# Down weights of a gated network: split into high and low part by GpSimd's transfers and a negation, in place of two conversions

## The chip, the core and the metric

The kernel runs on one core of a Trainium2 chip. The metric is the device time of one execution in microseconds (us); the number quoted is the median of several runs. A profiled execution shows each instruction, wait and transfer of one such run.

## What is computed

Two transformer blocks on 256 rows of width 2048, in float32. The change lies in the last part of the second block, a gated network whose inner width is 5632:

```python
h = rms_norm_2(x, ln_ffn_pre[l])
y = (jax.nn.silu(h @ w_gate[l]) * (h @ w_up[l])) @ w_down[l]
x = x + rms_norm_2(y, ln_ffn_post[l])
```

## The kernel before

Every matrix product is made of three matmuls in a reduced float32 form (F32R): each operand is split into a high part (the value rounded to F32R) and a low part (the value less the high part), and high x high, high x low and low x high are summed in PSUM. The activations are the stationary operand, the weights the moving one, 512 columns at a time.

**Weights.** SyncE loads them in chunks of 1 MiB (512 rows by 512 columns, 128 partitions x 4 rows of 2 KB) into a ring of four slots, `raw` (`load`, line 378). A chunk is two "halves". For each half ScalarE converts raw to `whi` (`hi`, line 637, the CAST at line 628), VectorE subtracts, `wlo` = raw - whi (`lo`, line 1540, the instruction at line 1548), and TensorE runs 12 matmuls of 512 columns (`half`, lines 2588 to 2590). `whi` and `wlo` have four places each, so a conversion waits until TensorE has used the half four before it (`pe_half`), a subtraction waits for its conversion (`hi_done`), TensorE for the subtraction (`lo_done`), and a load for the subtractions that emptied its slot.

**The gated network** has 11 groups of 512 inner columns. A group of the loop is, on TensorE: four down tiles of the group two behind in the loading order (two halves each, `ffn_downs`, into ps_b), the gate tile of a later group (eight halves, into ps_a), eight transposes of the product's rows (`u_transposes`), the up tile (eight halves, ps_a). ScalarE applies silu to the gate rows (`gate_rows`), VectorE multiplies with the up rows (`up_rows`), splits the transposed product into `uhi` and `ulo`, and adds each down tile into `ybuf` (`down_add`, line 2044). The groups are loops on each engine (`Fori`), nine iterations on ScalarE; what lies before and behind is written out. The order on an engine is the order in which its code is written; engines meet in semaphores alone. The last group's down tiles are done by blocks of 128 rows, so that the closing norm of the first block runs beside the second.

**GpSimd's queue.** Transfers that GpSimd issues are few: input rows (`load_rows`, line 1440, four of 128 x 2 rows of 2 KB) and transposed input (`load_flat`, line 1445, four of 128 rows of 4 KB). Its last stands before the gated network. The program is built with a scratch space for this queue that is set in the constructor:

```python
nc = _bacc.Bacc("TRN2", target_bir_lowering=False, num_devices=1, dynamic_dma_scratch_size=1024)
```

Of the kernel before, what the change touches and what calls it, by code (L numbers as in the profile page):

```python
# [112 lines left out]
def hybrid_blocks_kernel(nc, a, c_base, c_bands, out):  # L113
    es = ExitStack()
    with es:
# [46 lines left out]
        whi_last = sb("whi_last", [P, 4, 2, NT], F32R, at=spots["xhi"])  # L162
        wlo_last = sb("wlo_last", [P, 4, 2, NT], F32R, at=spots["xlo"])
# [4 lines left out]
        uhi2 = sb("uhi2", [P, 4, S], F32R, at=proj_at + 32768)  # L168
        ulo2 = sb("ulo2", [P, 4, S], F32R, at=proj_at + 36864)
# [81 lines left out]
        junk3 = sb("junk3", [P, D], at=base_at + 4 * C_MASK + 8192)  # L251
        assert place[0] <= nc.sbuf_usable_end, place[0]
# [76 lines left out]
        silu_done, relu_done = sem("silu_done"), sem("relu_done")  # L329
        stored = sem("stored")  # L330
# [6 lines left out]
        for name, tiles, chunks in (("memkv", 2, 4), ("in1", 2, 4), ("in1b", T1 - 1, 4), ("wout", 4, 4),  # L337
                                    ("mlp", 16, 8), ("in2", T2 - 1, 4), ("in2b", 2, 4), ("br", 8, 2),
                                    ("mixo", 4, 4), ("xk", 1, 4), ("xq", 1, 4), ("xv", 1, 4), ("xo", 4, 1), ("ffn", 11, 12)):
# [37 lines left out]
        def _(sp):  # L377
# [108 lines left out]
            def ffn_in(c, g, i=None):  # L486
                for n, w in enumerate((a["w_gate_2"][0], a["w_up_2"][0])):
                    for k in range(4):
                        cols = slice(g * NT, (g + 1) * NT) if i is None else bass.ds(i * NT + g * NT, NT)
                        load(c + 4 * n + k, w[k * CK * P:(k + 1) * CK * P, cols].rearrange("(k p) n -> p k n", p=P),  # L490
                             i=i, chunks=12)

            ng = D_FF2 // NT
            wd = a["w_down_2"][0]
            ffn_in(c0, 0)
            ffn_in(c0 + 8, 1)
            with sp.Fori(0, ng - 2) as i:
                mlp_down(c0 + 16, 0, wd, i, 12)
                ffn_in(c0 + 20, 2, i)
            mlp_down(c0 + 12 * ng - 8, ng - 2, wd)  # L500
            mlp_down(c0 + 12 * ng - 4, ng - 1, wd)
# [116 lines left out]
        def _(act):  # L618
# [747 lines left out]
            act.wait_ge(post_done, 16)  # L1366
            load_post_gain("ln_ffn_post_2")
# [8 lines left out]
            def gate_rows(g, i=None):  # L1376

                more = 0 if i is None else i
                q = q0 + 8 if g == 0 else q0 + 24 + 24 * (g - 1)
                act.wait_ge(pe_half, q + more * 24)  # L1380
# [22 lines left out]
            k0 = 32 + 24 * (ng - 2)  # L1403

            def last_hi(k):

                q, c = q0 + k0 + 8 + k, c0 + (k0 + 8 + k) // 2
                act.wait_ge(w_loaded[c % SLOTS], 16 * (loads_before(c) + 1))
                act.wait_ge(pe_half, q0 + k0 if k < 4 else q - 7)
                to = whi_last[:, k] if k < 4 else whi[:, q % 4]  # L1410
                copy(to, raw[:, c % SLOTS, 2 * (k % 2):2 * (k % 2) + 2]).then_inc(hi_done, 1)

            for k in range(8):
                hi(q0 + k0 + k, chunk=c0 + (k0 + k) // 2)
            last_hi(0)
            turned_hi(ng - 1, to=uhi2, ps=ps_a[:, 0:1024])
            for k in range(1, 8):
                last_hi(k)
# [17 lines left out]
        def _(pool):  # L1436
# [89 lines left out]
            load_flat(2, "mem_2_t")  # L1526

        @block.vector
        def _(dve):  # L1530
# [502 lines left out]
            def down_add(dst, t, q, i=None, per=16, first=False, n0=0, banks=2, scale=None):  # L2033

                dve.wait_ge(pe_half, q + (0 if i is None else i * per))
# [415 lines left out]
            def up_rows(g, i=None):  # L2451

                more = 0 if i is None else i
                q = q0 + 16 if g == 0 else q0 + 32 + 24 * (g - 1)
                dve.wait_ge(pe_half, q + more * 24)
# [12 lines left out]
            for k in range(24):  # L2468
                lo(q0 + 32 + k, chunk=c0 + 16 + k // 2)
                if k == 2:  # L2470
                    up_rows(1)
                if k in (4, 6, 8, 10):
                    down_add(ybuf, k // 2 - 2, q0 + 32 + k - 2, first=True, banks=4)
                if k == 18:
                    group_lo(1)
            with dve.Fori(1, ng - 2) as i:
                for k in range(24):
                    lo(q0 + 32 + k, i, 24, chunk=c0 + 16 + k // 2)
                    if k == 2:
                        up_rows(1, i)  # L2480
                    if k in (4, 6, 8, 10):
                        t = k // 2 - 2
                        down_add(ybuf, t, q0 + 32 + k - 2, i, 24, n0=dbase + t - 3, banks=4)
                    if k == 18:
                        group_lo(1, i)
            k0 = 32 + 24 * (ng - 2)

            def last_lo(k):

                q, c = q0 + k0 + 8 + k, c0 + (k0 + 8 + k) // 2  # L2490
                dve.wait_ge(hi_done, q + 1)
                to, x = (wlo_last[:, k], whi_last[:, k]) if k < 4 else (wlo[:, q % 4], whi[:, q % 4])
                V.tensor_tensor(to, raw[:, c % SLOTS, 2 * (k % 2):2 * (k % 2) + 2], x.bitcast(F32), ALU.subtract).then_inc(lo_done, 1)
# [37 lines left out]
            for k in range(16):  # L2531
                if k < 8:
                    lo(q0 + k0 + k, chunk=c0 + (k0 + k) // 2)
                else:
# [829 lines left out]
```

## Time and profile before

| | us |
|---|---|
| median of 3 runs (2469.64 to 2471.33) | 2469.87 |
| span of the profiled execution | 2466.3 |
| TensorE busy in it | 2455.9 |
| VectorE busy | 1546.9 |
| ScalarE busy | 1257.5 |
| GpSimd busy | 67.0 |

The profiled execution's span runs from its first to its last instruction; the measured time has a few us more around it. Busy time is the time in which an engine ran an instruction; waits and the issuing of transfers are not in it. PE is TensorE, PEld its weight loads, ACT is ScalarE, DVE is VectorE, POOL is GpSimd, SP is SyncE. A matmul's duration in the rows overlaps the next one's; the pace is read from their starts. "L628" is line 628 of the kernel.

### The profile page before, as it was taken

The numbers are of one execution on the slowest core, as the hardware profiler recorded it, in microseconds if no ns is written. First come the engines' busy times: TensorE is split into PE (matmuls) and PEld (weight loads), VectorE is DVE, ScalarE is ACT, GpSimd is POOL, SyncE is SP. The second block draws the span as 40 slices with busy tenths as digits, with TensorE's granted clock in tenths as the row PEclk, the third lists the DMA queues.
The fourth block names the chain that finished last, engine by engine and source line by source line (L and its number), as shares of the span: only waits on it lengthen the run. The fifth ranks groups of instructions, "written<-read, shape, count | busy, mean of one in ns | idle before, by whom it ended". The sixth has DMA issues, their size and how long they took to land.

```text
span 2466.3 us, 34456 instructions
## 1 busy us (share of the span) xinstructions
PE 2455.9 (100%) x13457; PEld 2192.8 (89%) x13457; DVE 1546.9 (63%) x2012; ACT 1257.5 (51%) x1728; POOL 67.0 (3%) x57
## 2 busy tenths in 40 slices
PE   9999999999999999999999999999999999999998
PEld 8888988999999999998888888888888888888887
DVE  7675475665656565666555767666755555555557
ACT  7675554644444444455444545566744444444444
POOL 1022120000000000000000000000000000000000
PEclk9999999999999999999999999999999999999999
DMA  9755656666666666666654446675565666566663
GB/s 327 230 173 160 213 188 205 187 202 192 203 190 207 198 204 194 197 204 222 220 172 137 155 124 226 242 249 189 172 216 197 200 204 198 195 202 204 196 197 135
DMA packets 244974, 488.84 MB, mean 198 GB/s; under 512 B 8016, under 2 KB 17776, under 8 KB 244112
## 3 DMA queue, kind: packets, MB, share of 16 engines
q1 hardware_dynamic: 240704, 470.09, 58.5%
q0 software_dynamic: 3312, 13.92, 1.6%
q10 hardware_dynamic: 864, 3.55, 0.4%
q8 instruction: 63, 1.03, 0.2%
q14 instruction: 31, 0.25, 0.0%
HBM read 485.43 MB, written 2.10 MB: 198 GB/s over the span
## 4 chain that ended last, share of the span: by engine, by line
PE 99%; DVE 1%; DMA 0%; ACT 0%; SPq 0%; issue 0%; DVEq 0%
PE ps_a L2588 21%; PE ps_a L2589 21%; PE ps_a L2590 21%; PE ps_b L2589 5%; PE ps_b L2588 5%; PE ps_b L2590 5%; PE ps_b L2603 2%; PE ps_a L2604 2%; PE ps_b L2602 2%; PE ps_a L2602 2%; PE ps_b L2604 2%; PE ps_a L2603 2%; PE ps_b L2643 1%; PE ps_b L2684 1%; PE ps_b L2967 0%; PE ps_b L2894 0%
## 5 line engine op out<-in xcount | busy, mean ns | idle before, releaser
L1548 DVE TENSOR_TENSOR wlo<-raw,whi 128x1024 fp32r<-128x1024 f32 (+2 forms) x881 | 1065.7, 1216 | 751.4 <-ACT whi L628 749.5
L628 ACT CAST whi<-raw 128x1024 fp32r<-128x1024 f32 (+3 forms) x889 | 912.7, 1032 | 1021.4 <-PE ps_a L2590 645.6
L2588 PE MATMUL ps_a<-whi,xhi 128*128 128x512 f32 (+2 forms) x1900 | 715.3, 376 | 0.0
L2590 PE MATMUL ps_a<-whi,xlo 128*128 128x512 f32 (+2 forms) x1900 | 708.3, 373 | 0.0
L2589 PE MATMUL ps_a<-wlo,xhi 128*128 128x512 f32 (+2 forms) x1900 | 708.3, 373 | 0.0
L2588 PEld LDWEIGHTS ps_a<-whi,xhi 128*128 128x128 f32 x1900 | 359.8, 189 | 49.6 <-issue 4.0
L2590 PEld LDWEIGHTS ps_a<-whi,xlo 128*128 128x128 f32 x1900 | 359.8, 189 | 46.9
L2589 PEld LDWEIGHTS ps_a<-wlo,xhi 128*128 128x128 f32 x1900 | 360.0, 189 | 45.1
L2602 PE MATMUL ps_a<-x2hi,whi 128*128 128x256 f32 x480 | 132.3, 276 | 0.0
L2604 PE MATMUL ps_b<-x2hi,wlo 128*128 128x256 f32 x480 | 132.3, 276 | 0.0
L2603 PE MATMUL ps_b<-x2lo,whi 128*128 128x256 f32 x480 | 132.3, 276 | 0.0
L2603 PE MATMUL ps_a<-x2lo,whi 128*128 128x256 f32 x480 | 132.2, 275 | 0.0
L2604 PE MATMUL ps_a<-x2hi,wlo 128*128 128x256 f32 x480 | 132.2, 275 | 0.0
L2602 PE MATMUL ps_b<-x2hi,whi 128*128 128x256 f32 x480 | 132.1, 275 | 0.0
L2588 PE MATMUL ps_b<-whi,uhi 128*128 128x512 f32 x320 | 121.5, 380 | 0.0
L2589 PE MATMUL ps_b<-wlo,uhi 128*128 128x512 f32 x320 | 121.4, 379 | 0.0
L2590 PE MATMUL ps_b<-whi,ulo 128*128 128x512 f32 x320 | 121.4, 379 | 0.0
L2588 PE MATMUL ps_a<-whi,muhi 128*128 128x512 f32 x272 | 103.4, 380 | 0.0
L2590 PE MATMUL ps_a<-whi,mulo 128*128 128x512 f32 x272 | 103.2, 379 | 0.0
L2589 PE MATMUL ps_a<-wlo,muhi 128*128 128x512 f32 x272 | 103.2, 379 | 0.0
L2603 PEld LDWEIGHTS ps_a<-x2lo,whi 128*128 128x128 f32 x480 | 92.2, 192 | 0.4
L2602 PEld LDWEIGHTS ps_a<-x2hi,whi 128*128 128x128 f32 x480 | 92.1, 192 | 0.4
(468 smaller groups left out, 3086.6 us busy)
## 6 DMA issues: line engine op xcount, KB each, us to landing
raw<-in_w_up SPq DMA_DIRECT2D x108, 1024.0 KB, 5.4
raw<-in_w_down SPq DMA_DIRECT2D x108, 1024.0 KB, 5.0
raw<-in_w_in SPq DMA_DIRECT2D x100, 1024.0 KB, 5.3
raw<-in_w_gate SPq DMA_DIRECT2D x44, 1024.0 KB, 5.1
raw<-in_w_out SPq DMA_DIRECT2D x16, 1024.0 KB, 5.0
raw<-in_w_mix_out SPq DMA_DIRECT2D x16, 1024.0 KB, 5.5
raw<-in_w_br_attn SPq DMA_DIRECT2D x8, 1024.0 KB, 5.0
raw<-in_w_br_pool SPq DMA_DIRECT2D x8, 1024.0 KB, 5.0
```

The source lines that it names most:

```text
L628: return nc.scalar.copy(o, i)
L1548: return V.tensor_tensor(wlo[:, q % 4, :, 0:cols], raw[:, c % SLOTS, 2 * j:2 * j + 2, 0:cols], whi[:, q % 4, :, 0:cols].bitcast(F32), ALU. ...
L2588: mm(o, x0, m0, start=first and j == 0, stop=False)
L2589: mm(o, x0, m1, start=False, stop=False)
L2590: ins = mm(o, x1, m0, start=False, stop=last and j == len(kbs) - 1)
L2602: mm(o, w0[:, j, c], m0, start=first and j == 0, stop=False)
L2603: mm(o, w0[:, j, c], m1, start=False, stop=False)
L2604: ins = mm(o, w1_[:, j, c], m0, start=False, stop=last and j == len(kbs) - 1)
L2643: ins = nc.tensor.transpose(o[:, m * P:(m + 1) * P], src[:, b, (kb + m) * P:(kb + m + 1) * P], ident)
L2684: ins = mm(ps_b[:, c + b * P:c + (b + 1) * P], k[:, x, b * P:(b + 1) * P], q[:, x, :, b * 64:(b + 1) * 64], start=True, stop=True)
```

## The change

Down weights no longer pass through `raw`, `whi` and `wlo`. GpSimd's queue brings them, chunk by chunk (t = 0 to 3 in each group g):

- `down_high`: two transfers of 512 KB that convert float32 to F32R write the chunk's high part to `dhi[t]`. From the second group on they wait until TensorE has used this chunk of the group before (`down_used`).
- `negate_down`: ScalarE writes the negated high part to `dlo[t]`, 128 x 2048 in one instruction, when both transfers have landed (`down_hi[t]`).
- `down_low`: two transfers that accumulate add the weights to `dlo[t]`, so that it holds weights less high part. They wait for the negation (`down_neg`). TensorE waits for them (`down_lo[t]`).

Four chunks of high and four of low part stay in SBUF for a group. The last group has buffers of its own (`dhi_end`, `dlo_end`, over raw, xhi and xlo). SyncE's loop loads gate and up weights alone, 8 chunks an iteration instead of 12. VectorE's four additions of a group stand together behind the fourth half. `uhi2` and `ulo2` move to the place of whi and wlo, and ScalarE issues the load of the closing gain behind the last but one group instead of ahead of the first. Semaphores of earlier stages are used again: `down_hi[t]` is x_flat0 to x_flat3, `down_used` is feature_squared.

```diff
+            def negate_down(t, g, i=None, x=dhi, low=dlo):
+                act.wait_ge(down_hi[t], HI0 + 32 * (g + 1) + (0 if i is None else i * 32))
+                nc.scalar.activation(low[t][:], x[t][:].bitcast(F32), ACT.Copy, scale=-1.0).then_inc(down_neg, 1)
...
+                if k >= 28:
+                    negate_down(k - 28, 0)
             with act.Fori(0, ng - 2) as i:
-                for k in range(24):
-                    hi(q0 + 32 + k, i=i, halves=24, chunk=c0 + 16 + k // 2)
-                    if k == 18:
+                for k in range(16):
+                    hi(q0 + 32 + k, i=i, halves=16, chunk=c0 + 16 + k // 2)
+                    if k == 3:
+                        negate_down(0, 1, i)
+                        negate_down(1, 1, i)
+                    if k in (4, 5):
+                        negate_down(k - 2, 1, i)
+                    if k == 10:
                         gate_rows(2, i)
                         turned_hi(1, i)
...
+            def down_high(t, g, x=dhi):
+                if g and x is dhi:
+                    pool.wait_ge(down_used, USED0 + 4 * (g - 1) + t + 1)
+                for j in range(2):
+                    pool.dma_start(x[t][:, 2 * j:2 * j + 2], down_src(t, g, j)).then_inc(down_hi[t], 16)
+            def down_low(t, g, low=dlo):
+                pool.wait_ge(down_neg, 4 * g + t + 1)
+                for j in range(2):
+                    pool.dma_start(low[t][:, 2 * j:2 * j + 2], down_src(t, g, j), accum_op=ALU.add).then_inc(down_lo[t], 16)
+            def down_group(g):
+                down_high(0, g)
+                down_high(1, g)
+                down_low(0, g)
+                down_high(2, g)
+                down_low(1, g)
+                down_high(3, g)
+                down_low(2, g)
+                down_low(3, g)
+            pool.wait_ge(pe_half, qf + 16)
+            pool.wait_ge(post_done, 16)
+            pool.wait_ge(silu_done, 2)
+            down_group(0)
+            for g in range(1, ng - 1):
+                down_group(g)
+            pool.wait_ge(lo_done, qf + 16 * ng)
+            down_high(0, ng - 1, x=dhi_end)
+            down_high(1, ng - 1, x=dhi_end)
+            down_low(0, ng - 1, low=dlo_end)
+            down_low(1, ng - 1, low=dlo_end)
+            pool.wait_ge(pe_half, qf + 16 * ng)
+            down_high(2, ng - 1, x=dhi_end)
+            down_high(3, ng - 1, x=dhi_end)
+            down_low(2, ng - 1, low=dlo_end)
+            down_low(3, ng - 1, low=dlo_end)
...
+            def ffn_low(g, i=None):
+                more = 0 if i is None else 16
+                for k in range(16):
+                    lo(q0 + 32 + 16 * g + k, i, more, chunk=c0 + 16 + 8 * g + k // 2)
+                    if k == 2:
+                        up_rows(g + 1, i)
+                    if k == 3:
+                        for t in range(4):
+                            ffn_add(t, g, i)
...
+            def ffn_downs(g, i=None):
+                more = 0 if i is None else i
+                pe.wait_ge(u_lo, gbase + g + 1 + more)
                 for t in range(4):
+                    pe.wait_ge(d_add, dbase + 4 * g + t - 1 + more * 4)
+                    pe.wait_ge(down_lo[t], LO0[t] + 32 * (g + 1) + more * 32)
```

On ScalarE, the start of one loop iteration before: the conversions of the first halves follow one another (raw's slots 0 to 1, `w_loaded` their loads).

```order
L628 CAST whi<-raw 128x1024 [waits pe_half]
L650 REGISTER_ALU [waits w_loaded0]
L628 CAST whi<-raw 128x1024 [waits pe_half]
L650 REGISTER_ALU [waits w_loaded1]
L628 CAST whi<-raw 128x1024 [waits pe_half]
```

The same place now, from the fourth conversion of the iteration on (dhi_157 to dhi_160 are the high parts of chunks 0 to 3, dlo_161 to dlo_164 the low ones).

```order
L632 CAST whi<-raw 128x1024 [waits pe_half]
L1395 REGISTER_ALU
L1396 ACTIVATE dlo_161<-dhi_157 128x2048 [waits x_flat0]
L1396 ACTIVATE dlo_162<-dhi_158 128x2048 [waits x_flat1]
L654 REGISTER_ALU [waits w_loaded2]
L632 CAST whi<-raw 128x1024 [waits pe_half]
L1396 ACTIVATE dlo_163<-dhi_159 128x2048 [waits x_flat2]
L654 REGISTER_ALU [waits w_loaded2]
L632 CAST whi<-raw 128x1024 [waits pe_half]
L1396 ACTIVATE dlo_164<-dhi_160 128x2048 [waits x_flat3]
L654 REGISTER_ALU [waits w_loaded3]
L632 CAST whi<-raw 128x1024 [waits pe_half]
```

Four negations now stand among the conversions of the gate tile's halves 3 to 6, each behind a wait for two transfers.

On GpSimd, the end of its program before: the last transfers, for the second block's memory.

```order
L1440 DMA mix<-in_mem 128x2x512 [waits t_ps]
L1440 DMA mix<-in_mem 128x2x512 x3
L1445 DMA mem_t<-in_mem_t 128x1024 [waits norm_sq]
L1445 DMA mem_t<-in_mem_t 128x1024 x3
L115 UNCONDITIONAL_BRANCH
```

Behind them now, the first group's sixteen transfers (the later groups have the same order, with a wait for feature_squared ahead of each chunk's first high transfer).

```order
L1545 DMA dhi_157<-in_w_down 128x2x512 [waits silu_done,post_done,pe_half]
L1545 DMA dhi_157<-in_w_down 128x2x512
L1545 DMA dhi_158<-in_w_down 128x2x512 x2
L1551 DMA dlo_161<-in_w_down 128x2x512 [waits down_negated]
L1551 DMA dlo_161<-in_w_down 128x2x512
L1545 DMA dhi_159<-in_w_down 128x2x512 x2
L1551 DMA dlo_162<-in_w_down 128x2x512 [waits down_negated]
L1551 DMA dlo_162<-in_w_down 128x2x512
L1545 DMA dhi_160<-in_w_down 128x2x512 x2
L1551 DMA dlo_163<-in_w_down 128x2x512 [waits down_negated]
L1551 DMA dlo_163<-in_w_down 128x2x512
```

GpSimd's queue, empty in this stage before, holds 176 transfers in a row, each of the shape of the four for mix.

## Rows read from the trace of the kernel before

**Rows 1.** The page: busy time, share and instructions; and the chain by engine
```profile
PE 2455.9 (100%) x13457; PEld 2192.8 (89%) x13457; DVE 1546.9 (63%) x2012; ACT 1257.5 (51%) x1728; POOL 67.0 (3%) x57
...
PE 99%; DVE 1%; DMA 0%; ACT 0%; SPq 0%; issue 0%; DVEq 0%
```

**Rows 2.** Waits of TensorE, whole program: us in total, times, longest
```profile
PE ps_b L2656 <- DVE stage_t L1679: 1.4, 1, 1.4
PE ps_a L2588 <- DVE wlo L1548: 0.4, 2, 0.2
PE ps_b L2967 <- DVE prob L2137: 0.3, 1, 0.3
PE ps_b L3193 <- DVE h L1663: 0.2, 1, 0.2
```

**Rows 3.** TensorE's instructions in time: start, duration, line; one group's tiles
```profile
1848.48 0.38 PE L2588 MATMUL ps_b<-whi,uhi 128*128 128x512 f32 x1
...
1869.20 0.38 PE L2588 MATMUL ps_a<-whi,xhi 128*128 128x512 f32 x1
...
1911.52 0.38 PE L2588 MATMUL ps_b<-whi,uhi 128*128 128x512 f32 x1
```

**Rows 4.** ScalarE in time, start of the gated network; in brackets idle before
```profile
1780.11 1.91 ACT L749 ACTIVATE junk<-h 128x2048 f32<-128x2048 f32 x1
...
1793.47 1.05 ACT L628 CAST whi<-raw 128x1024 fp32r<-128x1024 f32 x1 [1.54 <-PE ps_a L2590]
1796.06 1.05 ACT L628 CAST whi<-raw 128x1024 fp32r<-128x1024 f32 x1 [1.54 <-PE ps_a L2590]
```

**Rows 5.** Stretches: busy time by engine, PEclk, DMA share, GB/s
```profile
10.00:20.00 10.00, 9.55 (x43) 7.61 (x42) 7.64 (x12) 7.39 (x13) 0.00 (x0) 1.00 1.05 398
20.00:30.00 10.00, 10.00 (x48) 8.77 (x47) 8.99 (x11) 10.00 (x13) 2.28 (x4) 1.00 1.04 392
...
1914.50:1977.50 63.00, 63.00 (x297) 55.33 (x297) 36.56 (x35) 27.21 (x28) 0.00 (x0) 1.00 0.61 200
```

**Rows 6.** Groups by line, nine loop groups: busy us, mean ns, idle before
```profile
L1548 DVE TENSOR_TENSOR wlo<-raw,whi 128x1024 fp32r<-128x1024 f32 x216 | 263.5, 1223 | 198.1 <-ACT whi L628 198.1
L628 ACT CAST whi<-raw 128x1024 fp32r<-128x1024 f32 x216 | 226.7, 1049 | 307.7 <-PE ps_a L2590 196.8 <-PE ps_b L2590 110.9
```

**Rows 7.** GpSimd in time: issues of transfers by its queue
```profile
275.10 2.24 POOL L1440 DMA_DIRECT2D h<-in_x  x3 [15.39 <-PE ps_b L2681]
284.95 0.73 POOL L1440 DMA_DIRECT2D h<-in_x  x1 [7.62 <-issue]
...
1585.92 2.21 POOL L1440 DMA_DIRECT2D mix<-in_mem  x3 [1253.57 <-PE ps_b L2643]
1598.08 0.72 POOL L1440 DMA_DIRECT2D mix<-in_mem  x1 [9.95 <-issue]
1612.30 2.15 POOL L1445 DMA_DIRECT2D mem_t<-in_mem_t  x4 [13.50 <-ACT junk L727]
```

**Rows 8.** Waits of GpSimd: us in total, times, longest
```profile
POOL h L1440 <- issue: 17.4, 3, 7.6
...
POOL mix L1440 <- issue: 9.9, 1, 9.9
```

**Rows 9.** Landings after issue: eight transfers to h; two stretches with one alone
```profile
DMA to landing us min/median/max: 4.7/6.7/9.1
...
h<-in_x POOLq DMA_DIRECT2D x1, 512.0 KB, 5.6
...
h<-in_x POOLq DMA_DIRECT2D x1, 512.0 KB, 5.8
```

More of the change, by code:

```diff
@@ L329, in hybrid_blocks_kernel @@
         silu_done, relu_done = sem("silu_done"), sem("relu_done")
+        down_hi, HI0 = flat_loaded[1], 16
+        down_lo, LO0 = [ld[n] for n in ("cmp", "gw2", "base", "bias")], (32, 32, 16, 16)
+        down_neg, (down_used, USED0) = sem("down_negated"), (feature_squared, 4)
         stored = sem("stored")
@@ L1396, in _ @@
                     turned_hi(0)
+                if k >= 28:
+                    negate_down(k - 28, 0)
             with act.Fori(0, ng - 2) as i:
-                for k in range(24):
-                    hi(q0 + 32 + k, i=i, halves=24, chunk=c0 + 16 + k // 2)
-                    if k == 18:
+                for k in range(16):
[6 more added lines that the diff above has]
+                    if k == 10:
                         gate_rows(2, i)
                         turned_hi(1, i)
[L1403 to L1415, printed above, removed]
+            negate_down(0, ng - 1, x=dhi_end, low=dlo_end)
+            negate_down(1, ng - 1, x=dhi_end, low=dlo_end)
             turned_hi(ng - 1, to=uhi2, ps=ps_a[:, 0:1024])
-            for k in range(1, 8):
-                last_hi(k)
+            negate_down(2, ng - 1, x=dhi_end, low=dlo_end)
+            negate_down(3, ng - 1, x=dhi_end, low=dlo_end)
+            act.wait_ge(down_used, USED0 + 4 * (ng - 1))
+            load_post_gain("ln_ffn_post_2")
             load_sqrt()
@@ L2467, in _, with ffn_add @@
                     group_lo(0)
[L2468 to L2475, printed above, removed]
-            with dve.Fori(1, ng - 2) as i:
[L2477 to L2493, printed above, removed]
+            def ffn_add(t, g, i=None):
+                down_add(ybuf, t, USED0 + 4 * g + t + 1, i, 4, first=g == 0 and i is None, n0=dbase + 4 * g + t - 3 if g or i is not None else 0,
+                         banks=4, done=down_used)
+            def ffn_low(g, i=None):
[7 more added lines that the diff above has]
+                            ffn_add(t, g, i)
+                    if k == 10:
+                        group_lo(g + 1, i)
+            ffn_low(0)
+            with dve.Fori(1, ng - 2) as i:
+                ffn_low(0, i)
             def last_sum(b, t):
@@ L2529, in last_rows @@
                                            ALU.add).then_inc(post_done, 1)
[L2531 to L2534, printed above, removed]
-                    last_lo(k - 8)
-                if k == 2:
-                    up_rows(ng - 1)
-                if k in (4, 6, 8):
-                    t = k // 2 - 2
-                    down_add(ybuf, t, q0 + k0 + k - 2, n0=dbase + 4 * (ng - 2) + t - 3, banks=4)
-                if k == 10:
-                    down_add(ybuf, 3, q0 + k0 + 8, n0=dbase + 4 * (ng - 2), banks=4)
-                if k == 8:
-                    group_lo(ng - 1, x=uhi2, low=ulo2, ps=ps_a[:, 0:1024])
+            up_rows(ng - 1)
+            ffn_add(0, ng - 2)
+            ffn_add(1, ng - 2)
+            group_lo(ng - 1, x=uhi2, low=ulo2, ps=ps_a[:, 0:1024])
+            ffn_add(2, ng - 2)
+            ffn_add(3, ng - 2)
             dve.wait_ge(ld["gain"], 16 * 3)
@@ L3282, in _ @@
                 ffn_group(0, i)
-            k0 = 32 + 24 * (ng - 2)
-            pe.wait_ge(u_lo, gbase + ng - 1)
-            for t in range(4):
-                if t == 2:
-                    u_transposes(ng - 1, base_=gbase, ps=ps_a[:, 0:1024])
-                down_tile(q0 + k0 + 2 * t, t, dbase + 4 * (ng - 2) + t - 1, banks=4)
+            ffn_downs(ng - 2)
             pe.wait_ge(u_lo, gbase + ng)
```

79 lines of the change are left out of this document (43 added, 36 removed).

## Prediction

> **What bounds the kernel now.** I read the page's totals and its chain first: TensorE is busy for 2455.9 of 2466.3 us and makes up 99% of the chain [rows 1]. Then the list of what TensorE waited for over the whole program: four entries, 2.3 us in all, none in the gated network [rows 2]. Then the pace there. The down tiles of one group start at 1848.48, the gate tile behind them at 1869.20, the next group's down tiles at 1911.52 [rows 3]: 20.72 us for the down tiles, 63.04 us for a group. A group is 24 half-tiles, whose conversions on ScalarE stand 2.59 us apart because each waits for a buffer that TensorE frees (1793.47 to 1796.06, 1.54 us of it idle) [rows 4]; 24 x 2.59 = 62.2 us, and 0.9 us of transposes. So in this stage nothing but TensorE sets the time, its granted clock is 1.00, and DMA is busy for 0.61 [rows 5]. The matmuls stay the same in number and shape. There is thus nothing to win but those 2.3 us; the question is what the new chain of transfers can lose.
>
> **What is removed.** In nine loop groups 216 conversions (1.05 us) and 216 subtractions (1.22 us) [rows 6], a third of them for down weights. ScalarE idled 307.7 us before its conversions, waiting for TensorE, and VectorE 198.1 us before its subtractions, waiting for ScalarE. Taking work off engines that wait for TensorE is worth 0 us. The down loads also leave SyncE's queue: 0 us.
>
> **What is added: bytes.** A group brought 12 MiB; now 8 MiB by SyncE and 4 + 4 MiB by GpSimd's queue, 16 MiB in 63 us. By packets the share of 0.61 becomes 0.81. Saturated stretches moved 392 to 398 GB/s [rows 5], so 16.8 MB needs 43 us of 63. Bytes alone cost 0 us, even if the 4.2 MB that are added read as much again (54 us).
>
> **What is added: a serial chain on GpSimd's queue.** Per chunk t of a group: two transfers of 512 KB bring the high part (after TensorE has used the chunk of the group before), ScalarE negates it, two transfers add the weights. Eight pairs stand in one queue, in the order h0 h1 l0 h2 l1 h3 l2 l3. The trace has transfers of just this shape, 128 x 2 rows of 2 KB, from this queue. They start 0.73 us apart up to the third, and the fourth starts far behind: three at 275.10, the fourth at 284.95; three at 1585.92, the fourth at 1598.08 [rows 7]. Four transfers of the same bytes in one row per partition go out in 2.15 us at 1612.30. Between the third's issue and the fourth's lie 7.6 and 9.9 us, put down to "issue" [rows 8]; such a transfer lands 4.7 to 9.1 us after its issue [rows 9]. I read it so: the queue holds three transfers of this shape, and the fourth waits until those before have landed. The constructor's scratch size, 1024, is not changed.
>
> So a pair's second transfer waits for the pair before it. A lone one lands in 5.6 to 5.8 us [rows 9], and with the wait seen a little later a **high pair costs 6.0 us** in the chain. No row shows an accumulating transfer. Its lower bound is that plain pair, 6.0 us (less is excluded: it moves the same bytes into the same tile); its upper bound is two that go one at a time, each moving twice the bytes. 0.52 MB at 392 GB/s are 1.34 us, so a transfer is then 6.0 + 1.4 = 7.4 us and the pair 14.8 us. I take **7.4 us for a low pair**, a pair in the same pipeline that reads its tile as well as the weights; it is near the plain row, the only one there is.
>
> In a loop group, from T, the start of its down tiles: chunk 0 is free at T + 5.2; h0 lands at T + 5.2 + 0.7 + 5.6 = T + 11.5; then h1 at 17.5, l0 24.9, h2 30.9, l1 38.3, **h3 44.3**, l2 51.7, l3 59.1. The low parts are wanted from T + 63, so they are in time. But **the negations stand in ScalarE's order among the conversions**: the one of chunk 3 ahead of the conversion for the gate tile's half 6. That half is due on TensorE at T + 20.7 + 6 x 2.59 = T + 36.3. Before it come the negation (1.91 us, the row for 128 x 2048 [rows 4]), the conversion (1.05), VectorE's subtraction (1.22) and handoffs of some 0.3: h3 must land by T + 31.8. It is 12.5 us late, conversion, subtraction and TensorE queue behind it, and TensorE idles that long. (h2, by the same count, is 1.7 us late, which lies inside the 12.5.) Nine iterations: **112 us**.
>
> First group: its l0 starts only after the negation that stands behind half 28's conversion, at T - 15 (T now the first down tiles). l0 lands at T - 7.3, h2 at T - 1.3, its negation holds up half 31 by 5.9 us; l2 lands at T + 21.9 for a tile due at 16.3, l3 2.2 late too: 13.7 us. The chain of the next group starts behind l3 and is 22.6 us late rather than 12.5. Together **24 us**.
>
> Last group: its h0 may start 7.7 us before the last down tiles but one, in the order h0 h1 l0 l1 h2 h3 l2 l3. By the same steps l2 lands at 38.8 for a tile due at 26.8, l3 at 46.2 for one due at 41.4: **17 us**. The later gain load and the moved buffers lie behind this: 0 us.
>
> Sum: 112 + 24 + 17 = 153 us. The span was 2466.3 us and the median of the runs is 2469.87, so 3.6 us lie outside the span; they stay. 2469.87 + 153 is about **2620 us**. With every pair at 6.0 the lateness is 9.7, and the sum 87 + 18 + 11 = 116 us: 2586 us.
>
> What TensorE's clock does after such an idle is not in the sum: it was granted at 1.00 in every stretch read, and no row here has the lower level.
>
> **The rivals.**
> (a) Accumulating transfers go one at a time, 14.8 us a pair. For it: three plain ones fit, and an add needs its tile's old contents as well. Against it: nothing in the trace. Then h3 lands at T + 59.1, 27.3 us late: 246, and by the same steps 53 and 46 for the first and the last group: 345 us, 2815 us; if they cost only the room and not twice the bytes (12 us a pair), about 2735.
> By the Trainium skill, Collectives: The Full Stack, "The bandwidth ceiling: the fold count and why AG ≠ RS ≠ AR", an add inside the DMA engines needs two source reads, hence two read descriptors for each chunk of data. The page would speak for (a): twice the descriptors where three plain transfers are the limit. No row here shows an add.
>
> (b) The queue frees one transfer at a time, so that each waits only for the third before it. Against it: the fourth waited 7.6 and 9.9 us where the first must have landed earlier; for it: that pair of stretches has all four on one semaphore, here each pair has its own. h3 then lands at T + 34 to T + 37, 2.2 to 5.0 us late: 20 to 45 us, with some 15 at the two ends, 2510 us.
>
> (c) Not slower: the new transfers are hidden. Place: h3 against the conversion of half 6. Five pairs lie between h0's landing (T + 11.5) and the limit (T + 31.8), so it decides at 4.1 us a pair: below that no iteration loses anything, and the time is 2470 us, at most 2474. It needs transfers that overlap beyond three, or land in less than any row shows.
>
> (d) Faster: TensorE's waits of 2.3 us are all there is, and none lies here. A gain over 0.2% would need shorter matmuls.
>
> That the change doesn't do what it says I give nothing: ScalarE's order shows the negations in place of conversions, GpSimd's the sixteen transfers of a group.
>
> **How the numbers follow.** Forecast (chain at 6.0 to about 8 us a pair, 2560 to 2680): 0.53. (a) 0.22, (b) 0.10, (c) 0.12, (d) 0.03. The range goes from 2485, the mildest end of (b), to 2780, which takes in most of (a); it leaves out (c), (d) and the top of (a), 2 in 10. A measurement of this kernel tells about 0.2% (4.9 us) from no change: slower 0.53 + 0.22 + 0.10 = 0.85, same 0.12, faster 0.03.
>
> **What would show it.** Right: TensorE's list of waits gets entries that end at VectorE's subtraction, once in each of nine iterations, at the gate tile's half 6, of about 12 us; ScalarE idles before the negation of chunk 3 until a DMA lands; GpSimd's issues come in threes with gaps. Wrong: gaps between GpSimd's issues only where a used chunk or a negation is awaited (then (b) or (c)); low pairs whose second transfer always waits for the first (then (a)); TensorE waiting at the down tiles in the loop, which I hold to be in time; or a DMA share near 1, with SyncE's loads late, which would make the bytes the bound after all.

## The result and the profile after

The changed kernel takes 2733.04 us (median of 4 runs, 2728.87 to 2734.2) against 2470.6 us for the kernel before: a ratio of 1.106, 95% interval 1.1046 to 1.1078. That is 262 us, where 150 were forecast (2620 us). The profiled execution has a span of 2727.1 us, 260.8 more than before.

The page of the kernel after: busy time, share and instructions; the software queue's packets, MB and share of the 16 engines; the chain by engine (before: [rows 1]).

```profile
PE 2512.3 (92%) x13457; PEld 2223.0 (82%) x13457; DVE 1440.4 (53%) x1924; ACT 1244.2 (46%) x1684; POOL 239.7 (9%) x233
...
q0 software_dynamic: 51184, 106.21, 17.9%
...
PE 77%; issue 13%; DMA 4%; POOL 3%; ACT 2%; DVE 1%; SPq 0%; ACTq 0%; DVEq 0%; POOLq 0%
```

Two things are to be seen. TensorE does the same 13457 instructions but is busy for 56.4 us more; and "issue", time in which an engine (here GpSimd) waited for nothing that the profile shows, is now 13% of the chain. The rest of the difference stands in TensorE's waits, which were 2.3 us before [rows 2]. Waits of the kernel after, all engines: us in total, times, longest.

```profile
PE ps_a L2627 <- DVE wlo L1601: 157.2, 20, 12.9
...
PE ps_a L3352 <- DMA dlo_end<-in_w_down: 31.8, 3, 19.4
...
PE ps_b L3311 <- DMA dlo<-in_w_down: 16.1, 2, 11.4
...
ACT dlo L1396 <- DMA dhi<-in_w_down: 375.8, 38, 24.9
...
POOL dlo L1551 <- issue: 396.3, 79, 8.2
```

157.2 + 31.8 + 16.1 = 205.1 us of waits, and 56.4 us of longer busy time: 261.5, the 260.8 us of the span within a microsecond. L2627 is a gate or up half, L3311 a down tile in the loop, L3352 one in the last group, L1601 VectorE's subtraction, L1396 the negation, L1551 an adding transfer.

Three loop groups in a row, each from one group's first high transfer to the next: length, busy time of TensorE (and others), granted clock, DMA share, GB/s. Before, a group took 63.04 us at a clock of 1.00 [rows 3, 5].

```profile
2059.20:2142.44 83.24, 66.64 (x298) 57.35 (x297) 26.83 (x28) 25.95 (x23) 15.70 (x16) 0.90 0.78 202
2142.44:2226.47 84.03, 68.92 (x298) 58.74 (x297) 26.83 (x28) 25.96 (x23) 15.74 (x16) 0.88 0.77 200
2226.47:2310.00 83.53, 67.05 (x300) 57.67 (x299) 27.25 (x29) 25.95 (x23) 16.14 (x17) 0.90 0.78 202
```

The same group on GpSimd (its issues; in brackets the idle time before one): dhi is a high transfer, dlo an adding one.

```profile
2059.20 1.49 POOL L1545 DMA_DIRECT2D dhi<-in_w_down  x2 [16.70 <-PE ps_b L3313]
2064.38 1.49 POOL L1545 DMA_DIRECT2D dhi<-in_w_down  x2 [3.69 <-PE ps_b L3313]
2070.33 1.24 POOL L1551 DMA_DIRECT2D dlo<-in_w_down  x1 [4.46 <-issue]
2076.60 1.23 POOL L1551 DMA_DIRECT2D dlo<-in_w_down  x1 [5.03 <-issue]
2077.34 1.26 POOL L1545 DMA_DIRECT2D dhi<-in_w_down  x1
2082.80 0.73 POOL L1545 DMA_DIRECT2D dhi<-in_w_down  x1 [4.21 <-issue]
2087.14 1.21 POOL L1551 DMA_DIRECT2D dlo<-in_w_down  x1 [3.60 <-issue]
2093.60 1.22 POOL L1551 DMA_DIRECT2D dlo<-in_w_down  x1 [5.25 <-issue]
2094.34 1.24 POOL L1545 DMA_DIRECT2D dhi<-in_w_down  x1
2100.33 0.73 POOL L1545 DMA_DIRECT2D dhi<-in_w_down  x1 [4.75 <-issue]
2104.55 1.25 POOL L1551 DMA_DIRECT2D dlo<-in_w_down  x1 [3.48 <-issue]
2110.69 1.22 POOL L1551 DMA_DIRECT2D dlo<-in_w_down  x1 [4.90 <-issue]
2119.97 1.22 POOL L1551 DMA_DIRECT2D dlo<-in_w_down  x1 [8.05 <-issue]
2129.15 1.20 POOL L1551 DMA_DIRECT2D dlo<-in_w_down  x1 [7.97 <-issue]
```

An adding transfer is in flight alone or beside one plain transfer, never beside a second adding one: that starts 6.1 us and more after the first, about as long as the first needs to land (5.8 to 9.6 us, median 6.0). The second plain transfer behind an adding one waits as well (4.21 and 4.75 us), and so does the adding one behind a high pair (3.60 and 3.48 us). ScalarE and TensorE in that group (idle before, in brackets):

```profile
2070.08 1.91 ACT L1396 ACTIVATE dlo<-dhi 128x2048 fp32r<-128x2048 f32 x1 [3.32 <-DMA dhi<-in_w_down]
...
2086.89 1.91 ACT L1396 ACTIVATE dlo<-dhi 128x2048 fp32r<-128x2048 f32 x1 [8.79 <-DMA dhi<-in_w_down]
2088.70 1.03 ACT L632 CAST whi<-raw 128x1024 fp32r<-128x1024 f32 x1
2104.29 1.91 ACT L1396 ACTIVATE dlo<-dhi 128x2048 fp32r<-128x2048 f32 x1 [14.56 <-DMA dhi<-in_w_down]
2106.11 3.87 ACT L632 CAST whi<-raw 128x1024 fp32r<-128x1024 f32 x4
```

```profile
2091.04 0.80 PE L2627 MATMUL ps_a<-whi,xhi 128*128 128x512 f32 x1 [3.67 <-DVE wlo L1601]
2108.45 0.80 PE L2627 MATMUL ps_a<-whi,xhi 128*128 128x512 f32 x1 [12.93 <-DVE wlo L1601]
```

ScalarE stands before the negation of chunk 3 until that chunk's high part lands, and four conversions come out behind it without a gap: nothing but the negation held them by then. TensorE stands 3.67 us before half 5 and 12.93 us before half 6, and its first matmul then takes 0.80 us instead of 0.38: the lower of the two clock levels, 1.2 GHz and not 2.4.

### The profile page after: what moved, and what is told of

Same layout as the page of the kernel before. It is cut to its first block, busy times and chain, and to the rows that moved or that the text cites. A ratio compares the mean times of both kernels' runs of the same rounds, so it can differ in the third digit from the quotient of the medians.

```text
span 2727.1 us, 34197 instructions
## 1 busy us (share of the span) xinstructions
PE 2512.3 (92%) x13457; PEld 2223.0 (82%) x13457; DVE 1440.4 (53%) x1924; ACT 1244.2 (46%) x1684; POOL 239.7 (9%) x233
## 3 DMA queue, kind: packets, MB, share of 16 engines
q0 software_dynamic: 51184, 106.21, 17.9%
## 4 chain that ended last, share of the span: by engine, by line
PE 77%; issue 13%; DMA 4%; POOL 3%; ACT 2%; DVE 1%; SPq 0%; ACTq 0%; DVEq 0%; POOLq 0%
PE ps_a L2627 17%; PE ps_a L2628 17%; PE ps_a L2629 17%; DMA dhi<-in_w_down 3%; POOL dlo L1551 2%; PE ps_b L2641 2%; PE ps_b L2642 2%; PE ps_a L2642 2%; PE ps_a L2641 2%; PE ps_b L2643 2%; PE ps_a L2643 2%; PE ps_b L2629 2%; PE ps_b L2628 2%; PE ps_b L2627 2%; POOL dhi L1545 1%
## 5 line engine op out<-in xcount | busy, mean ns | idle before, releaser
L1601 DVE TENSOR_TENSOR wlo<-raw,whi 128x1024 fp32r<-128x1024 f32 (+2 forms) x801 | 964.9, 1214 | 932.9 <-ACT whi L632 931.0
L632 ACT CAST whi<-raw 128x1024 fp32r<-128x1024 f32 (+3 forms) x805 | 821.3, 1030 | 858.0 <-PE ps_a L2629 602.1
L2627 PE MATMUL ps_a<-whi,xhi 128*128 128x512 f32 (+2 forms) x1900 | 734.2, 386 | 157.0 <-DVE wlo L1601 157.0
L2627 PEld LDWEIGHTS ps_a<-whi,xhi 128*128 128x128 f32 x1900 | 368.5, 194 | 218.6 <-DVE wlo L1601 166.2
L1396 ACT ACTIVATE dlo<-dhi 128x2048 fp32r<-128x2048 f32 x40 | 76.5, 1912 | 375.8 <-DMA dhi<-in_w_down 375.8
L3311 PE MATMUL ps_b<-dhi,uhi 128*128 128x512 f32 x320 | 123.9, 387 | 16.1 <-DMA dlo<-in_w_down 16.1
L1551 POOL DMA_DIRECT2D dlo<-in_w_down x80 | 98.1, 1226 | 416.3 <-issue 396.3
L3312 PE MATMUL ps_b<-dlo,uhi 128*128 128x512 f32 x320 | 123.3, 385 | 0.0
L3313 PE MATMUL ps_b<-dhi,ulo 128*128 128x512 f32 x320 | 123.1, 385 | 0.0
L2097 DVE TENSOR_TENSOR ybuf<-ybuf,ps_b 128x512 f32<-128x512 f32 x72 | 46.3, 684 | 128.3 <-PE ps_b L3313 128.3
L1545 POOL DMA_DIRECT2D dhi<-in_w_down x80 | 69.4, 868 | 438.9 <-PE ps_a L2629 192.3
```

The lines of the kernel that those rows point to most:

```text
L632: return nc.scalar.copy(o, i)
L1551: pool.dma_start(low[t][:, 2 * j:2 * j + 2], down_src(t, g, j), accum_op=ALU.add).then_inc(down_lo[t], 16)
L1601: return V.tensor_tensor(wlo[:, q % 4, :, 0:cols], raw[:, c % SLOTS, 2 * j:2 * j + 2, 0:cols], whi[:, q % 4, :, 0:cols].bitcast(F32), ALU. ...
L2627: mm(o, x0, m0, start=first and j == 0, stop=False)
L3311: mm(o, x0, m0, start=kb == 0, stop=False)
L3312: mm(o, x0, m1, start=False, stop=False)
```

## The experiments

**Its rivals**: adding transfers move slowly, room or no room; ScalarE's order is the whole cause; the bytes are too many. The lower clock is either a consequence of TensorE's standing still or comes from something else in the changed kernel. Each row of this table is one profiled execution, except for the medians; waits are TensorE's for weights and down tiles (less than 1 us of them ahead of the gated network), and "busy" is its busy time over the 2455.9 us of before.

| kernel | room, bytes | negations | low transfers | waits, us | busy, us | median, us |
|---|---|---|---|---|---|---|
| the change | 1024 | early | add | 205.1 | +56.4 | 2733.0 |
| small_low | 1024 | early | add, 256 KB | 201.2 | +53.0 | 2721.5 |
| late_neg | 1024 | late | add | 166.5 | +57.7 | 2688.8 |
| plain_low | 1024 | early | no add | 62.7 | +31.5 | 2567.0 |
| room2 | 2048 | early | add | 56.4 | +26.9 | 2552.0 |
| room3 | 3072 | early | add | 37.8 | +20.6 | 2524.8 |
| room2_late | 2048 | late | add | 21.0 | +7.9 | 2496.4 |
| room3_late | 3072 | late | add | 16.8 | +5.7 | 2489.9 |
| plain_late | 1024 | late | no add | 13.7 | +7.5 | 2487.5 |
| plain_room3 | 3072 | early | no add | 4.5 | +2.5 | 2475.9 |
| no_low | 1024 | early | none | 0.6 | +1.7 | 2468.5 |
| idle_before | kernel before, with pauses | | | 153.1 | +50.8 | 2669.1 |

### Without the addition (plain_low)

```diff
-pool.dma_start(low[t][:, 2 * j:2 * j + 2], down_src(t, g, j), accum_op=ALU.add).then_inc(down_lo[t], 16)
+pool.dma_start(low[t][:, 2 * j:2 * j + 2], down_src(t, g, j)).then_inc(down_lo[t], 16)
```

> The low parts are fetched by the same transfers without the addition, so the negated high part is overwritten and the subtraction is left out of the result; bytes from memory, order, waits and buffers stay. Theory (room): the software queue holds the descriptors of about three plain transfers, and an adding one takes the room of two, so that only one adding transfer is in flight. Without the addition a low pair should cost what a high pair costs, 4 to 6 us instead of 12.5, h3 should land 13 us or more earlier, TensorE's waits behind VectorE's subtraction at half 6 should fall from 12.9 us to 0 to 8 us a group, and the time to 2490 to 2590 us. Rival (bytes): if the second 106 MB through this queue, or plain bandwidth, is what delays h3, the time stays at 2700 to 2733. Rival (order on ScalarE alone): the in-order negation holds the conversions however short the transfers are, and the time stays above 2650.

Measured: 2566.95 us, ratio to before 1.040 (1.0383 to 1.0418). The same bytes from the same addresses, in the same order, and 166 us less. It is the addition that costs, not the second trip of the weights. The rivals of bytes and of order alone are out; what order and the small room leave together is seen in the waits that stay (57.3 us behind VectorE's subtraction, longest 6.7).

### More room (room2, room3)

```diff
-    nc = _bacc.Bacc("TRN2", target_bir_lowering=False, num_devices=1, dynamic_dma_scratch_size=1024)
+    nc = _bacc.Bacc("TRN2", target_bir_lowering=False, num_devices=1, dynamic_dma_scratch_size=2048)
...
-        place = [1152]
+        place = [2176]
...
-        hid = sb("hid", [P, 2, NSA_G, 16])
+        hid = sb("hid", [P, 2, NSA_G, 16], at=spots["stage_t"])
```

(hidr, kcbd and hidt go the same way; room3 has 3072 and 3200.)

> The room that the kernel reserves for the software queue's descriptors is doubled, from 1024 to 2048 bytes per partition; four small tiles of the second block are laid over a tile that is free by then to make place, and nothing else changes. Theory (room): a whole low pair and at least one plain transfer fit at once, so the second adding transfer goes out 1.2 us after the first instead of 6.3 us or more; h3 lands in time, the waits behind half 6 go, and the time falls to 2475 to 2530 us. Rival (moving): if an adding transfer itself moves its bytes at half speed or less, two of them in flight take 12 us as one after the other does, and the time stays above 2680. Rival (order on ScalarE): above 2650.

> As the kernel with 2048 bytes, with 3072 bytes of room for the queue's descriptors. Theory (room): five adding transfers fit, GpSimd waits for room nowhere in the loop, and the time is 2468 to 2490 us, as much as before the change and no less, since TensorE is at its floor there. If 2048 bytes gave all there is, the two are within 5 us of each other. Rival (moving): above 2680 in both.

Measured: 2552.01 us, ratio 1.0337 (1.0319 to 1.0354), and 2524.77 us, ratio 1.0222 (1.0205 to 1.024). Room alone takes back 181 and 208 of 262 us; "moving alone" (over 2680) is out. Both are above the times that the theory gave. GpSimd with 3072 bytes, the start of one group:

```profile
2075.02 1.48 POOL L1545 DMA_DIRECT2D dhi<-in_w_down  x2 [31.97 <-PE ps_b L3313]
2080.21 1.43 POOL L1545 DMA_DIRECT2D dhi<-in_w_down  x2 [3.71 <-PE ps_b L3313]
2082.96 2.48 POOL L1551 DMA_DIRECT2D dlo<-in_w_down  x2 [1.32 <-ACT dlo L1396]
2085.39 1.53 POOL L1545 DMA_DIRECT2D dhi<-in_w_down  x2
2088.28 2.50 POOL L1551 DMA_DIRECT2D dlo<-in_w_down  x2 [1.36 <-ACT dlo L1396]
```

Two adding transfers now go out back to back; the second follows h0 after 9.2 us instead of 17.4, and GpSimd waits for room 11 times in the whole stage, 17.5 us. What stays is on ScalarE in the same group, and the group's length:

```profile
2104.21 1.91 ACT L1396 ACTIVATE dlo<-dhi 128x2048 fp32r<-128x2048 f32 x1 [4.93 <-DMA dhi<-in_w_down]
```

```profile
2075.02:2140.89 65.87, 63.30 (x298) 55.17 (x297) 26.83 (x28) 25.97 (x23) 15.78 (x16) 1.00 0.95 256
```

With four and more in flight each lands later, so the negation of chunk 3 still holds conversions up, and TensorE idles 2.6 us of this group.

### Later negations (late_neg, then room3_late and room2_late)

```diff
-                    if k == 3:
-                        negate_down(0, 1, i)
-                        negate_down(1, 1, i)
-                    if k in (4, 5):
-                        negate_down(k - 2, 1, i)
+                    if k in (3, 4, 10, 14):
+                        negate_down((3, 4, 10, 14).index(k), 1, i)
```

> The room stays at 1024 bytes; in the loop the four negations stand on ScalarE behind its conversions 3, 4, 10 and 14 instead of 3, 3, 4 and 5. Theory: GpSimd's chain (four high and four low parts, some 67 us at its transfers' measured gaps) is longer than the group's 63 us whatever the order, so the waits move from half 6 to the second conversion group and the down tiles, with a period of 68 to 78 us instead of 83.5 and a time of 2600 to 2680. Rival (order alone): if the place of the negations is the whole cause, the period falls to 63 and the time to 2470 to 2520, the first and the last group's waits staying.

Measured: 2688.81 us, ratio 1.0888 (1.087 to 1.0906), just above the theory's range and far from the rival's. A group's length from chunk 0's second high transfer to the next group's:

```profile
2126.68:2206.23 79.55, 68.65 (x301) 58.55 (x299) 26.75 (x27) 25.54 (x23) 15.76 (x18) 0.94 0.81 211
2206.23:2285.00 78.77, 66.93 (x297) 57.68 (x296) 26.75 (x27) 25.54 (x23) 15.93 (x18) 0.94 0.82 213
```

GpSimd's sixteen transfers are one unbroken chain now, twelve of them waiting for room, and it takes 79 us. I had put it at 67: the plain transfers behind an adding one wait for room too (4.22, 3.33, 6.33 and 7.16 us in that group). With this chain, order can't save the kernel; with room it can:

> The room of 3072 bytes together with the later negations (behind ScalarE's conversions 3, 4, 10 and 14). With the room alone 38 us of TensorE's waits and 20 us of lower clock are left, the waits of 1.7 us and more at half 6 of each group, where ScalarE still stands at a negation for the high part of chunk 3. Theory (order on ScalarE is what is left): with the negations later the loop's waits go, the period is 63.0 us, only the first and last group's waits stay, and the time is 2472 to 2492 us; it does not go below the kernel before. Rival (bytes): with the room of 3072 bytes the loop moved 257 GB/s at a DMA share of 0.95; if that is a limit of its own, the period stays at 65 us, the waits move to the down tiles, and the time stays at 2510 to 2530.

> The addition as in the change, 2048 bytes of room and the later negations. Theory: with 3072 bytes and this order 2490 us were measured; 2048 bytes hold three adding transfers, GpSimd's chain of a group takes some 50 us, under 63, and the time is 2488 to 2505 us. Rival (the room still limits the loop): the period is 65 us or more and the time above 2515.

Measured: 2489.9 us, ratio 1.0084 (1.007 to 1.0098), and 2496.41 us, ratio 1.011 (1.0093 to 1.0126). A loop stretch of room3_late, with the columns as above:

```profile
2010.00:2073.00 63.00, 63.00 (x297) 55.24 (x296) 27.07 (x28) 25.83 (x24) 15.74 (x16) 1.00 0.98 267
```

TensorE is busy for the whole 63 us at a clock of 1.00, as before [rows 5]: in the loop the change now costs nothing. What is left are the two ends (in room3_late 9.3 us before the last group's down tiles, 7.1 behind VectorE's subtraction, 5.7 of busy time: 22.1 us, and its span is 21.7 over that of before). The rival on bytes is out too: a DMA share of 0.98 cost no time.

### Smaller adding transfers (small_low)

```diff
...
-                for j in range(2):
-                    pool.dma_start(low[t][:, 2 * j:2 * j + 2], down_src(t, g, j), accum_op=ALU.add).then_inc(down_lo[t], 16)
+                for j in range(4):
+                    pool.dma_start(low[t][:, j:j + 1], down_row(t, g, j), accum_op=ALU.add).then_inc(down_lo[t], 16)
...
```

> Room of 1024 bytes and the old order; each low chunk is fetched by four adding transfers of 256 KB instead of two of 512 KB. Theory (the room is counted in descriptors, so by what a transfer moves): three of the small adding ones fit at once where one large one did, more bytes are in flight, and the time falls from 2733 to 2600 to 2700 us. Rival (the queue allows one adding transfer at a time, whatever its size): four in a row with a fixed cost each make a low part take 14 to 18 us instead of 12.5, and the time rises above 2760.

Measured: 2721.47 us, ratio 1.1025 (1.1008 to 1.1042): between the two, so both numbers missed. GpSimd in one group:

```profile
2105.05 1.78 POOL L1555 DMA_DIRECT2D dlo<-in_w_down  x2 [3.19 <-issue]
2110.96 2.62 POOL L1555 DMA_DIRECT2D dlo<-in_w_down  x3 [4.13 <-issue]
2118.08 0.87 POOL L1555 DMA_DIRECT2D dlo<-in_w_down  x1 [4.50 <-issue]
2124.42 0.86 POOL L1555 DMA_DIRECT2D dlo<-in_w_down  x1 [5.47 <-issue]
```

Three adding transfers of 256 KB do go out in a row, as three plain ones of 512 KB do: the limit goes by size, not by one at a time, and an adding transfer counts as a plain one of twice its bytes would. That half of the theory holds. But to have three in flight now and then, and then to wait for landings again, moved the bytes hardly faster. I had counted what fits, not how soon it comes free: chunk 2's fourth goes out at 2110.96, when its third, from 2105.6, has landed after 5.0 us, though its first, from 2100.9, had landed after 5.1 us, at 2106.0 (more on this in the last section).

### The high part and the negation alone (no_low)

```diff
                 down_high(1, g)
-                down_low(0, g)
                 down_high(2, g)
...
-                    pe.wait_ge(down_lo[t], LO0[t] + 32 * (g + 1) + more * 32)
+                    pe.wait_ge(down_neg, 4 * g + t + 1 + more * 4)
...
```

> The adding transfers are left out, with the low weights that they bring: the down product's low part is the negated high part alone, which is a part of the computation left undone; high parts, negations, their places and all waits on them stay, and TensorE waits for the negation instead. Theory: without adding transfers the room holds three high transfers, h3 lands early, ScalarE's negations in their old places delay nobody, and the time is 2470 to 2490 us. Rival (ScalarE's order alone, or the negations' 1.91 us each before half 5): waits of 3 us and more at half 5 or 6 stay in each group, and the time is above 2500.

Measured: 2468.51 us, ratio 0.9999 (0.999 to 1.0008). The negations stand where they stood in the change and cost nothing. Their place harms only when the high part is late.

### The addition's own price, with room and with order (plain_room3, plain_late)

The two edits are those of plain_low, with room3's and with late_neg's.

> Both at once: low parts fetched without the addition (which is left out of the result) and 3072 bytes of room; the negations in their old places. With the addition this room gave 2525 us, and without it the small room 2567. Theory (room, then the price of moving): the adding transfers keep the DMA engines longer for the same bytes (18.0% of the span against 14.0% for the queue's 106 MB), so that h3 still landed late with the large room; without addition and with room it lands in time and the time is 2470 to 2490 us. Rival (what is left at the large room is order and the gap between two uses of a tile alone, and the addition has no price once the room is there): 2515 to 2530 us, as with the addition.

> No addition (left out of the result), the small room of 1024 bytes, and the later negations. Theory: GpSimd's chain for a group is then some 36 us of gaps between issues, well under 63, so that nothing but the first and the last group waits, and the time is 2475 to 2495 us; the addition is what makes the small room too small. Rival (three plain transfers in flight are too few for 16 of them in 63 us): the waits move to the down tiles, as they did with the addition, and the time stays above 2530.

Measured: 2475.94 us, ratio 1.0027 (1.0017 to 1.0037), and 2487.52 us, ratio 1.0071 (1.0054 to 1.0088). With 3072 bytes of room the addition still costs 2524.77 - 2475.94 = 49 us: so it has a price beside the room. The queue's share points at moving: 17.9% of 2727.1 us are 488 us in the change, 14.0% of 2559.9 are 358 without the addition, 8.1% of 2468.0 are 200 without the low transfers. The low weights took the engines 288 us with the addition and 158 without, 1.8 times as long (with 3072 bytes 254 and 151 us, 1.7 times). The Trainium skill, Collectives: The Full Stack, "The bandwidth ceiling: the fold count and why AG ≠ RS ≠ AR", has an add inside the DMA engines read two sources with two descriptors; the 1.7 to 1.8, and the adding transfer that fills the room of two, agree. And plain_late shows that the small room carries sixteen plain transfers a group, if the order lets them come a little late.

### TensorE's clock (idle_before)

```diff
...
+            for g in range(D_FF2 // NT - 2):
+                for k, times in ((5, 2), (6, 7)):
+                    pool.wait_ge(pe_half, q_first + 24 * g + k)
+                    for n in range(times):
+                        pool.wait_ge(paused, 9 * g + (k - 5) * 2 + n)
+                        G.memset(pause[:], 0.0).then_inc(paused, 1)
...
-                up_tile(q0 + 40 + 24 * g, i, 24)
+                for k in range(8):
+                    if k in (5, 6):
+                        pe.wait_ge(paused, (2, 9)[k - 5] + more * 9)
+                    half(q0 + 40 + 24 * g + k, (0, 1), (2 * k, 2 * k + 1), k == 0, k == 7, i=i, halves=24)
```

> The kernel before, with its order and transfers as they were, and TensorE made to stop in each of nine groups for about 3.8 us before half 5 and 13 us before half 6 of the gate tile, for as long as GpSimd fills a spare tile two and seven times (1.80 us each). Nothing of the change is in it. Theory (the lower clock comes from TensorE's own standing still): beside the waits of some 152 us TensorE's busy time rises by 35 to 60 us over 2455.9, the granted clock in the loop is 0.88 to 0.93, and the time is 2655 to 2685 us. Rival (the lower clock in the changed kernel comes from its transfers or anything else in it): busy time stays within 10 us of 2455.9, the clock at 1.00, and the time is 2620 to 2630.

Measured: 2669.14 us, ratio 1.0809 (1.0792 to 1.0825). Its page and TensorE's waits, then most of its loop by stretch:

```profile
PE 2506.7 (94%) x13457; PEld 2220.0 (83%) x13457; DVE 1546.7 (58%) x2012; ACT 1258.0 (47%) x1728; POOL 213.2 (8%) x138
```

```profile
PE ps_a L2598 <- POOL pause L1536: 153.1, 18, 13.2
```

```profile
1914.00:2560.00 646.00, 526.78 (x2304) 450.65 (x2303) 286.14 (x275) 211.56 (x210) 113.73 (x63) 0.89 0.46 150
```

153.1 us of pauses bring 50.8 us of longer busy time and a granted clock of 0.89, at a DMA share of 0.46 and with none of the change's transfers. Standing still is enough to explain the 56.4 us; nothing else in the changed kernel is needed. The Trainium skill, TensorE: Matmul & The Clock Gate, "HAM oscillation — how this bites in real kernels", tells the same of matmuls that wait for transfers: each wait is paid twice, as the wait and as slow matmuls behind it.

## Why the prediction was right in kind and short in size

**The number.** 262 us were lost where 150 were forecast. Of the difference, 52 us are waits (205.1 against 153) and 56.4 us the lower clock. The band that the forecast's own prices gave, 2560 to 2680 us, does not hold 2733; the range up to 2780 does, because it was stretched to take in most of rival (a). That it held is (a)'s merit, not that of the forecast's price for an adding pair.

**TensorE at its floor, nothing to win; removed work worth 0.** Right. No kernel of this mechanism came below the one before; no_low, with nothing late, is level with it.

**Bytes cost 0.** Right in the time, not in the share: 0.81 was forecast for 63 us. plain_room3 has 0.84 at 266 GB/s, but with the addition it is 0.98, because adding bytes occupy the engines 1.7 to 1.8 times as long. I had named a share near 1, with late loads, as a sign that the bytes are the bound; room3_late has it and loses nothing in the loop.

**The chain and where it harms.** Right, in place and form: the wait ends at VectorE's subtraction, at the gate tile's half 6, once in each iteration (with a shorter one before half 5), ScalarE idles before the negation of chunk 3, and the down tiles in the loop are in time but for the first group. With T = 2059.20 - 5.2 = 2054.0 the steps stand beside each other:

| | h0 | h1 | h2 | h3 |
|---|---|---|---|---|
| lands, forecast | T + 11.5 | T + 17.5 | T + 30.9 | T + 44.3 |
| its negation starts, measured | T + 10.8 | T + 16.1 | T + 32.9 | T + 50.3 |

**The term that was mis-sized: the low pair.** Up to h1 the forecast is about 1 us long; from there a low and a high pair together take 16.8 and 17.4 us (h1 to h2, h2 to h3), where 6.0 + 7.4 = 13.4 were put down. The low pair is the term: l0 takes 12.1 us, from 2070.33 until its second transfer, from 2076.60, has landed after 5.9 us, at 2082.5, and h2 is down 4.4 us later. That makes h3 6 us later and the group's wait 16.6 instead of 12.5 us. I had taken 7.4 us "near the plain row, the only one there is" and thought two adding transfers would go out together. The trace of before had no add, so the row could not tell; of the two bounds, 6.0 and 14.8, the upper was the better guide: between the two adding transfers of a pair lie 6.1 to 6.5 us, and some 9 us between the last three of this group, where no high pair stands between them. The sign that was named for rival (a), a low pair whose second transfer always waits for the first, is in every group.

**The ends.** Last group 31.8 us, where 17 were forecast: the same term, since low pairs stand there two and two. First group: until 1925 us TensorE waited 17.6 us for VectorE and 16.1 for down tiles, where 13.7 were forecast ahead of the chain's extra lateness; the rest of its 24 can't be read apart from the loop's first iteration. All waits together: 205.1 against 153.

**The term that was left out: the clock.** "No row here has the lower level", so its price was set at nothing. Nor was the clock at 1.00 in every stretch before: in the last 60 us, where TensorE idles for 7.6, it was granted at 0.98 (columns as above).

```profile
2406.00:2466.00 60.00, 52.37 (x259) 46.13 (x257) 44.46 (x61) 25.64 (x40) 0.00 (x0) 0.98 0.38 130
```

Idle times of this size were in the forecast themselves, and the two levels, 1.2 and 2.4 GHz, bound what a slow stretch can cost. It measured 56.4 us, more than a third of the forecast loss. idle_before would have given it beforehand.

**Rival (a).** In its milder form (adding transfers one at a time, costing the room only) it gave about 2735 us, and 2733 were measured. Its mechanism is what came. Its number is closer than its working: it has 265 us of waits and no clock, where there were 205.1 and 56.4. Its stronger form (twice the bytes as well, 2815 us) is half true, with 1.7 to 1.8 times the engine time but no 14.8 us a pair. (b), (c) and (d) did not come.

What stays open: that an adding transfer fills twice the room is read from what goes out together (three plain, one adding, three adding of half the size) and from the cure by more room; no view shows the queue's fill itself. That the addition's 49 us with 3072 bytes come from moving is argued from the queue's share, not shown by a run. Nor was a third arrangement tried that would take the two ends' 20 us out of room3_late.

## What to carry to other kernels

Before weights are moved to converting and adding transfers, count what the software queue can hold at its reserved size, with an adding transfer as two plain ones; an engine that issues into a full queue waits for landings, and everything queued behind it waits too. Put an operation that waits for a transfer behind the work of its engine that others need first: with room and order this loop cost nothing, without them 20 us a group. And when a forecast has the matmul engine stand for several microseconds again and again, add the slow matmuls behind each stop, here a quarter to a half of the idle time (56.4 of 205.1 us in the change, 50.8 of 153.1 in idle_before, 31.5 of 62.7 in plain_low).

## What the hardware showed that I had not expected

Room comes back by semaphore, not by transfer, as far as the traces tell. In the changed kernel's group above, h2's first transfer, from 2077.34, landed after 6.6 us, at 2083.9, and its second, from 2082.80, after 4.1 us, at 2086.9. Both count on `down_hi[2]`. The adding transfer behind them would have had its room from 2083.9 on, beside one plain transfer; it went out at 2087.14. The two transfers of h2, each listed alone: count, KB, us from issue to landing.

```profile
dhi<-in_w_down POOLq DMA_DIRECT2D x1, 512.0 KB, 6.6
dhi<-in_w_down POOLq DMA_DIRECT2D x1, 512.0 KB, 4.1
```

With room for three plain transfers and an adding one counted as two, all 118 waits on "issue" before a down transfer of the changed kernel end 0.27 to 0.34 us after the landing that leaves nothing in flight on a semaphore; were each transfer's room given back by itself, 40 of them should have ended 1.2 us and more earlier. Before the change the fourth transfer to h, all four on one semaphore, waited until 284.95 [rows 7], though the first, from 275.10, had landed after 4.7 us. Room for transfers into one tile but on four semaphores came back singly there: a transfer went out at 34.46, when the third of them, from 26.80, had landed after 7.3 us, while the fourth, from 28.70, needed 7.5. No run gave the change's transfers a semaphore each, so what that would win is not shown.

An adding transfer holds GpSimd 1.22 us at its issue, a plain one 0.73, for the same shape and bytes. The Trainium skill, Perfetto Trace Analysis, "DMA Instruction — SWDGE (GPSIMD)", says that such an instruction's time in the profile ends when the descriptors are written, not when the bytes are moved; the 1.22 fits with more descriptors to write.

The busy share of the DMA engines says little about the bytes that they could still move: 0.98 at 266 GB/s in room2_late's loop without a microsecond lost on TensorE, and 1.05 at 398 GB/s at the start of the kernel [rows 5].

Doubling the room to 2048 bytes gave most of what there was (181 us with the old order, 192 with the new); 3072 bytes gave another 27 and 7.
